# A two-layer mixer kernel: another layout of the odd mixer, and the first three slices of the first feed-forward tile by tile

**Trace summary.** The page is one execution under the profiler, slowest core; times in us unless marked ns, Lnnn a source line. Parts: engine busy times, 40 slices in busy tenths (PEclk is TensorE's granted clock), DMA queues, the critical chain, the costliest instruction groups (busy, mean ns, idle before and its releaser), DMA issues.

```text
span 2871.1 us, 46007 instructions; the slowest of 8 cores (2864.1 to 2871.1 us)
## 1 busy us (share of the span) xinstructions
PE 2656.5 (93%) x15632; PEld 1453.9 (51%) x15676; DVE 1333.0 (46%) x2353; ACT 809.7 (28%) x1551; POOL 238.7 (8%) x348
## 2 busy tenths in 40 slices
PE   5999999888888987999999999999998769999997
PEld 2555555444444442555555555555544535555554
DVE  3233244566675775242342633424567654424326
ACT  4111102331556665201102311011371452010113
POOL 0311210014001000000000000000000110000000
PEclk9999999999999997999999999999999879999999
DMA  6422322153221130213113032132362542131213
GB/s 156 79 44 51 68 38 37 8 61 56 37 46 37 21 45 1 49 22 59 34 23 59 8 56 45 23 53 41 91 156 56 92 110 41 23 60 25 39 30 119
DMA packets 106268, 150.64 MB, mean 52 GB/s; under 512 B 41120, under 2 KB 76800, under 8 KB 106032
## 3 DMA queue, kind: packets, MB, share of 16 engines
q0 software_dynamic: 50656, 92.67, 21.1%
q1 hardware_dynamic: 55392, 55.02, 6.3%
HBM read 202.87 MB, written 33.18 MB: 82 GB/s over the span
## 4 chain that ended last, share of the span: by engine, by line
PE 81%; DVE 6%; issue 5%; DMA 3%; ACT 3%; SPq 1%; DVEq 0%; ACTq 0%; POOL 0%; POOLq 0%
PE ps L506 81%; DVE arena L1447 2%; SPq L1896 1%; DMA yd_phases<-arena 1%; DVE arena L1255 1%; DVE arena L1355 0%; ACT arena L1199 0%; DMA xT<-x_kept 0%; DMA cpc<-arena 0%; DMA xT<-xT_in 0%; DVE xT L1305 0%; DMA yT<-arena 0%; DVE arena L1413 0%; ACT arena L1084 0%; DVE arena L1513 0%
## 5 line engine op out<-in xcount | busy, mean ns | idle before, releaser
L506 PE MATMUL ps<-arena,poolA 128*128 128x416 bf16 (+1 forms) x8320 | 1485.9, 340 | 31.6 <-DVE arena L1364 15.9
L506 PEld LDWEIGHTS ps<-arena,poolA 128*128 128x128 bf16 x8320 | 816.0, 98 | 679.0 <-issue 55.4
L506 PE MATMUL ps<-arena,poolB 128*128 128x416 bf16 (+3 forms) x4456 | 780.4, 332 | 37.6 <-DVE xT L1305 16.6
L1290 DVE TENSOR_TENSOR arena<-ps,arena 128x416 bf16<-128x416 f32 (+1 forms) x440 | 258.7, 588 | 953.9 <-PE ps L506 953.9
L977 ACT ACTIVATE arena<-ps 128x416 bf16<-128x416 f32 (+1 forms) x440 | 226.2, 514 | 1435.1 <-PE ps L506 1435.0
L506 PEld LDWEIGHTS ps<-arena,poolB 128*128 128x128 bf16 (+1 forms) x4456 | 414.7, 98 | 388.7 <-issue 88.1
L1279 DVE SCALAR_TENSOR_TENSOR xT<-ps,xT 128x416 f32<-128x416 f32 (+1 forms) x640 | 375.3, 587 | 206.8 <-PE ps L506 206.5
L506 PE MATMUL ps<-arena 128*128 128x512 bf16 (+8 forms) x1369 | 255.6, 298 | 62.5 <-ACT arena L1184 14.1
L506 PEld LDWEIGHTS ps<-arena 128*128 128x128 bf16 (+2 forms) x1408 | 114.4, 99 | 171.5 <-issue 138.2
L1255 DVE SCALAR_TENSOR_TENSOR arena<-xT,pv_sb,arena 128x416 bf16<-128x416 f32 (+3 forms) x280 | 170.1, 640 | 55.8 <-ACT arena L961 31.9
L1447 DVE TENSOR_REDUCE arena<-ps 128x1 f32<-128x512 f32 (+2 forms) x320 | 174.5, 600 | 19.0 <-PE ps L506 17.5
(11 more groups left out here) (123 smaller groups left out, 901.6 us busy)
## 6 DMA issues: line engine op xcount, KB each, us to landing
poolA<-wgu POOLq DMA_DIRECT2D x88, 512.0 KB, 5.6
poolB<-wd POOLq DMA_DIRECT2D x88, 256.0 KB, 9.5
xT<-xT_in SPq DMA_DIRECT2D x32, 208.0 KB, 10.7
yT<-arena SPq DMA_DIRECT2D x32, 208.0 KB, 2.1
toeplitz<-arena SPq DMA_DIRECT2D x32, 160.0 KB, 5.8
poolA<-ewa POOLq DMA_DIRECT2D x10, 512.0 KB, 9.8
xT<-toeplitz SPq DMA_DIRECT2D x4, 1280.0 KB, 19.3
x_kept<-xT SPq DMA_DIRECT2D x4, 1248.0 KB, 5.2
```

What stands on the lines that cost most here:

```text
L506: return pe.matmul(out, lhsT=lhsT, rhs=rhs, start=start, stop=stop, skip_group_check=True)
L1290: dve.tensor_tensor(out=hT[gi % 2][:, fl, t0:t0 + m], in0=PS[2 + b][:, :m], in1=sg[b][:, :m], op=ALU.mult).then_inc(*sig("h", "h", i, f, t))
```

**Starting point.**

| what | us |
|---|---|
| time, median of 3 (2876.94 to 2880.15) | 2878.62 |
| the profiled execution's own time | 2873.01 |
| its span on the slowest core | 2871.1 |
| TensorE busy in the span | 2656.5 (93%) |
| TensorE still at the norm of the last tile at the start | 47.7 |
| odd mixer, from the end of feed-forward 2 to feed-forward 3 | 2085 to 2385 |
| TensorE idle in these 300 us, by stretches | 66 |
| Gelu 128x416, bank read strided, output contiguous | 0.52 |
| Gelu 128x416, bank read contiguous, output strided | 2.0 |
| reduce of half the channel groups on VectorE | 3.2 |

**Task.**

```python
def run_trunk(x, ...):
    for l in range(DEPTH):                       # DEPTH = 2
        x = x + 0.5 * swiglu(rmsnorm(x), wg, wu, wd)      # D 1024, D_FF 2816
        h = rmsnorm(x)
        y = even_mixer(h) if l % 2 == 0 else odd_mixer(h)
        x = x + y
        x = x + 0.5 * swiglu(rmsnorm(x), wg, wu, wd)
    return rmsnorm(x)

def odd_mixer(h, ...):
    u, vv, ga, gb = jnp.split(h @ w_in, O_SPLITS, axis=-1)   # 512 columns each
    u = jax.nn.gelu(u)
    vv = layernorm(jax.nn.gelu(vv), ln_g, ln_b)
    yc = u * spatial_gate(vv, ws, bs)
    g = ga * jax.nn.sigmoid(gb)
    cd, new_cconv = causal_dwconv(g, cconv_ctx, dw)          # 31 taps
    yd = jax.nn.silu(layernorm(cd + dw_b, cn_g, cn_b))
    return jnp.concatenate([yc, yd], axis=-1) @ w_out
```

**Patch.** Gate and up projections of the first feed-forward's first three weight slices go tile by tile, and the norm of tile t + 1 stands inside tile t; GpSimd loads only two slices ahead of its constants and squares two of the eight chunks. In the odd mixer Gelu, Sigmoid, the gate product and the last residual read the banks with a stride and write contiguously. The convolution's result makes its trip back through memory as normed fp32, ahead of Silu, which then runs on four tiles a part and writes into X; the sums over channel groups are a tree of additions on GpSimd. Outs and ins of the trip move to other queues, three of the last four convolutions and the spatial gates move, and the order of the output projection is new for tiles 0 and 1.

```diff
+FIRST = 3
+
+
+def ffn_steps(i):
+
+    steps = [("gu", 0, fl, t) for t in range(5) for fl in range(FIRST)] if i == 0 else []
+    for kind, gi, fl in ffn_jobs():
+        if kind == "down":
+            steps.append((kind, gi, None, None))
+        elif i > 0 or gi > 0 or fl >= FIRST:
+            steps += [(kind, gi, fl, t) for t in range(5)]
+    return steps
+
+
...
         def yd_part(P, cc):
-            if P == 2:
-                return yd_last[:, cc]
-            return xn[:, cc, 8 * PT0[P]:8 * PT0[P] + 832].rearrange("p (s n) -> p s n", s=PH)
+            return X[:, 8 * cc:8 * cc + 8, PT0[P]:PT0[P] + PW[P]]

         def yd_tile(t, cc):
-            part = yd_part(t // 2, cc)
-            return part if t == 4 else part[:, :, 52 * (t % 2):52 * (t % 2) + 52]
+            P, n = t // 2, TT[t][1] // PH
+            return X[:, 8 * cc:8 * cc + 8, PT0[P] + 52 * (t % 2):PT0[P] + 52 * (t % 2) + n]

         def part_of(t):
             return t // 2

             return ap.rearrange("p (n s) -> p s n", s=PH)

-        SQ8 = [sq_start, sq_ffn, sq_even, sq_ffn, sq_ffn, sq_odd, sq_ffn]
+        tree = [rstd2[0], rstd2[0], rstd2[1]]
+
+        def yd_out_aps(P, i):
+
+            o, w = cd(P, 8 * i, 8), PW[P]
+            k = o.shape[2]
+            return [(yd_d[P][1024 * i + 128 * k * r:1024 * i + 128 * k * (r + 1), :].rearrange("(k p) t -> p k t", p=128), o[:, r])
+                    for r in range(o.shape[1])]
+
+        def yd_in_aps(P, cc):
+
...
-            def proj(b, w, t, src):
+            def proj(b, w, t, src, normed=None):

                 t0, n = TT[t]
                 for c in range(DC):
+                    if normed is not None:
+                        pe.wait_ge(*of("xn", normed, t, c))
                     ins = mm(PS[b][:, :n], w[:, c, :], src[:, c, t0:t0 + n], c == 0, c == DC - 1)
                 return ins

...
+                    if t == 0:
+                        pe.wait_ge(*of("load", "wgu", i, f))
+                    b = count["gu"] % 2
+                    count["gu"] += 1
+                    if f == 0 and i > 0:
+                        pe.wait_ge(*of("xn", k, t, DC - 1))
+                    take(b, ("sg", i, f, t))
+                    proj(b, w[:, 0], t, xn, 0 if f == i == 0 else None).then_inc(*sig(f"ps{b}", "gate", i, f, t))
+                    if f == i == 0 and t < 4:
+                        norm_tile(0, t + 1)
+                    take(2 + b, ("h", i, f, t))
+                    proj(2 + b, w[:, 1], t, xn).then_inc(*sig(f"ps{2 + b}", "up", i, f, t))

...
-                for t in range(5):
+                for u in range(3):
+                    conv(2, u, u)
+                one(0, 0)
+                one(1, 0)
+                squares(1, 0)
+                squares(1, 1)
+                one(0, 1)
+                one(1, 1)
+                conv(2, 3, 3)
+                squares(1, 2)
+                squares(1, 3)
+                for c in range(2, DC):
+                    one(c, 0)
+                    if c == 4:
+                        sums(2)
+                for c in range(2, DC):
+                    one(c, 1)
+                    if c == 3:
+                        squares(2, 0)
+                        squares(2, 1)
+                    if c == 5:
+                        squares(2, 2)
+                        squares(2, 3)
+                norm_tile(5, 0)
+                for t in range(2, 5):
                     for c in range(DC):
                         one(c, t)
-                        if t == 0 and c == 2:
-                            squares(1, 0)
-                            squares(1, 1)
-                        if t == 0 and c == 4:
-                            squares(1, 2)
-                            squares(1, 3)
-                        if t == 1 and c == 4:
-                            squares(2, 0)
-                            squares(2, 1)
-                        if t == 1 and c == 6:
-                            squares(2, 2)
-                            squares(2, 3)
-                    if t == 0:
-                        sums(2)
-                    if t >= 1:
-                        norm_tile(5, t - 1)
+                    norm_tile(5, t - 1)
                 norm_tile(5, 4)

             pe.wait_ge(*of("const", 7))
-            for t in range(5):
-                norm_tile(0, t)
...
+                    if i == f == 0 and t < 4:
+                        norm_rstd(0, t + 1)
+                    if i == 0 and f == FIRST - 1 and t < 3:
+                        norm_squares(0, t + 2, x_loaded, range(6))
...
-                        dst, src = uT[:, i, :, t0 // PH:(t0 + m) // PH], phases(PS[b][:, :m])
-                        if i % 2:
-                            dst, src = dst.rearrange("p s n -> p n s"), src.rearrange("p s n -> p n s")
-                        act.activation(out=dst, in_=src, func=AF.Gelu_apprx_tanh).then_inc(*sig("uT", "uT", i, t))
+                        act.activation(out=uT[:, i, :, t0 // PH:(t0 + m) // PH], in_=phases(PS[b][:, :m]), func=AF.Gelu_apprx_tanh).then_inc(*sig("uT", "uT", i, t))
...
-                    act.activation(out=sgb[b][:, :m], in_=PS[2 + b][:, :m], func=AF.Sigmoid).then_inc(*sig("sgb", "sgb", cc, t))
+                    act.activation(out=sgb[b][:, :m].rearrange("p (s n) -> p s n", s=PH), in_=phases(PS[2 + b][:, :m]),
+                                   func=AF.Sigmoid).then_inc(*sig("sgb", "sgb", cc, t))
...
+            def yd_in(P, cc):
+                act.wait_ge(*of("yd out", P, cc))
+                for dst, src in yd_in_aps(P, cc):
+                    act.dma_start(out=dst, in_=src).then_inc(*dsig(f"amv{cc}", "yd in", P, cc))
+
             def silu(P, cc):
                 w = PW[P]
-                act.wait_ge(*of("zn", P, cc))
-                for k in range(8 * cc, 8 * cc + 8):
-                    act.activation(out=X[:, k, PT0[P]:PT0[P] + w], in_=cd_one(P, k), func=AF.Silu,
-                                   scale=pv[:, PV_CNG + k:PV_CNG + k + 1],
-                                   bias=pv[:, PV_CNB + k:PV_CNB + k + 1]).then_inc(*sig("yd", "yd", P, k))
+                act.wait_ge(*of("yd in", P, cc))
+                src = cd(P, 8 * cc, 8)
+                r = src.shape[1]
+                act.activation(out=yd_part(P, cc).rearrange("p (r k) t -> p r k t", r=r), in_=src, func=AF.Silu,
+                               scale=pv[:, PV_CNG + cc:PV_CNG + cc + 1],
+                               bias=pv[:, PV_CNB + cc:PV_CNB + cc + 1]).then_inc(*sig("yd", "yd", P, cc))

             def odd_out():
                 x_ready = lambda c, t: ("pres", "yd", c, t)
                 for i in range(4):
                     square(1, i)
                 deviation(1)
-                silu(1, 0)
-                silu(1, 1)
                 mean(2)
-                silu(1, 2)
-                silu(1, 3)
                 norm_squares(5, 0, x_ready)
                 for i in range(4):
                     square(2, i)
                 deviation(2)
+                for cc in range(4):
+                    yd_in(1, cc)
+                for cc in range(4):
+                    silu(1, cc)
                 norm_rstd(5, 0)
                 norm_squares(5, 1, x_ready)
+                for cc in range(4):
+                    yd_in(2, cc)
                 for cc in range(4):
                     silu(2, cc)
                 norm_rstd(5, 1)
                 for t in range(2, 5):
...
+                        if i == 0 and f < 2 and t < 4:
+                            for c in range(4 * f, 4 * f + 4):
+                                norm_part(0, t + 1, c)
...
-                    dst = buf[:, :, off:off + pm // PH]
-                    in0, in1 = phases(PS[b][:, :pm]), phases(sgb[b][:, :pm])
-                    if cc % 2:
-                        dst, in0, in1 = [x.rearrange("p s n -> p n s") for x in (dst, in0, in1)]
-                    dve.tensor_tensor(out=dst, in0=in0, in1=in1, op=ALU.mult).then_inc(*sig("g", "g", cc, t))
+                    sg_ = sgb[b][:, :m].rearrange("p (s n) -> p s n", s=PH)
+                    dve.tensor_tensor(out=buf[:, :, off:off + pm // PH], in0=phases(PS[b][:, :pm]), in1=sg_[:, :, 0:pm // PH],
+                                      op=ALU.mult).then_inc(*sig("g", "g", cc, t))
...
-            def add_up(P, hf):
-                w = PW[P]
-                dve.wait_ge(*of("cd", P, (2 if P == 2 else 4) * (hf + 1) - 1))
-                if P > 0:
-                    dve.wait_ge(*of("s1", P - 1))
-                dve.tensor_reduce(out=ssum[hf][:, :w], in_=cd(P, 16 * hf, 16).rearrange("p r k t -> p t r k"),
-                                  axis=mybir.AxisListType.XY, op=ALU.add).then_inc(*sig("conv_dve", "sum", P, hf))
-
...
-                        x = xT[:, c, t0:t0 + n]
-                        y = PS[b][:, :n].rearrange("p (s n) -> p s n", s=PH)
-                        if c % 2:
-                            x = phases(x)
-                        else:
```

(202 more changed lines are left out.)

87 lines of the change are left out of this document (31 added, 56 removed).

**Estimate beforehand.** TensorE was taken to bind the kernel except at its start and in the odd mixer, where the change acts. From 2878.6 us, minus 20 at the start and 25 in the odd mixer gave about 2834 us, range 2808 to 2860.

**Outcome.** The kernel now needs 1.2% less time.

The changed kernel takes 2844.66 us (median of 4 runs, 2842.75 to 2848.02) where the kernel before takes 2879.39 us in the same comparison: ratio 0.9878, with a 95% interval of 0.9859 to 0.9896. That is 34.7 us less. (In some executions of the experiments the cores of one die ran at a lower clock; the ratios and the single times given there leave those executions out.)

What follows compares the result with a forecast made beforehand.

Steps and rivals of the forecast that it cites:

- 20 us at the start: First feed-forward: first projection near 19 us instead of about 50, less norms in the stream and new waits: minus 20 us.
- 25 us in the odd mixer: Odd mixer, where TensorE idles some 66 us from 2085 to 2385: 15 us before the trip, 10 at it.
- Direction and place: Whole kernel: faster with chance 0.93, the gain coming at the start and in the odd mixer.
- the work ahead of the trip through memory: Odd mixer before the trip: shorter waits behind the v rows and conv norm squares, a gain of 15 us.
- the trip, forecast as a gain: Odd mixer's trip: freed outs, earlier x and larger Silus against twice the bytes and 4 MB of weights: 10 us gained.
- the first projection starts near 19 us: Start: tile 0's x and two weight slices, 3.8 MB, take 14 us at 276 GB/s before the first projection.
- an unbroken stream: First feed-forward: a tile has 8 us of work against 6 us of loading, so the stream should run on.
- two waits: Odd mixer before the trip: 8.4 us behind the v rows and 14.1 us for the conv norm's squares count.
- ScalarE was rarely last there: Odd mixer: strided-output Gelu takes 2.0 us against 0.52 with strided bank read, but ScalarE is rarely last.
- The strongest way to the other side: fp32 trip, GpSimd's tree and loads pile up, tiles 2 and 4 wait 20 us more each: near 2895 us; slower 0.04.

**Why the prediction was right or wrong.**

The forecast was 2834 us, from 20 us at the start and 25 us in the odd mixer, and the range 2808 to 2860 us. The time is 2844.7 us. Direction and place held, and the start came out much as forecast. In the odd mixer the total came near the forecast while neither of its two terms did: the work ahead of the trip through memory gained about three times what was forecast, and the trip, forecast as a gain, cost time. That the two errors offset each other is luck.

The main cause of the gain is two separate savings of nearly the same size, the start and the odd mixer. With the new start alone in the old kernel the ratio was 0.9945, some 16 us; with the new odd mixer alone it was 0.9937, some 18 us; the product, 0.9882, is the full change's 0.9878 within the intervals (each about 0.002 either way).

The start: 16 us measured for 20 forecast, mechanism right. The step that was off is that the first projection starts near 19 us: it started at 23.3. The x of tile 0 and two weight slices, 3.8 MB, were costed at the 276 GB/s of the second 20 us, but the first 20 us moved 192 GB/s. The last chunk of tile 0 landed at 18.6 us, and its square, the statistics, and 0.73 us for each of eight normed chunks came behind it. The forecast of an unbroken stream held from 26.2 us on: the longest wait of TensorE in the rest of that feed-forward was 1.9 us.

The odd mixer before its trip through memory: 15 us forecast, 44 measured. From the first projection to the point where TensorE first waits for the second of the trip's three parts, with the same work behind it, 240.1 us became 196.4 (slowest cores; 241 and 196 by the median of the cores), though the first part's trip already cost 7.9 us of waiting there. The forecast named two waits, and both shrank: the 8.4 us in which the gate product stood behind the last v rows are 0.7, the 14.1 us for the squares of the conv norm are 3.9. What it left out is as large. TensorE also waited 24.9 us for VectorE, which took the convolution's result out of the banks, summed over channel groups and added the gate's bias; those waits are 5.6 us now, 1.5 of them for the sums on GpSimd. TensorE's idle time in the stretch fell from 50.1 to 20.5 us, and its busy time from 190.1 to 175.9 us for the same matmuls (1,478 and 1,471 records), at a granted clock of 0.96 instead of 0.87. That a stretch with fewer waits also runs at a higher clock was not in the forecast's sum. It is read from two traces; no run isolates it. The strided bank reads took 12 us off ScalarE's Gelus (20.1 to 8.0 us), but TensorE had waited only 0.5 us for those: as forecast, ScalarE was rarely last there. What each edit of the mixer is worth no run separated.

The trip through memory: 10 us forecast as a gain, 28 measured as a loss, and this is the step that failed. From the same point to the last feed-forward 55.1 us became 82.9 (54 and 80 by the median of the cores). The forecast held that outs which no longer stand behind ins, x that comes back sooner and larger Silus outweigh twice the bytes and the 4 MB of weights beside them. They did not. TensorE's waits for the trip in the changed kernel are 45.0 us, 37 of them in one nearly idle stretch, where 10.8 us had been put to the trip before. Over the whole odd mixer its idle time only fell from 63 us in 295 to 60 us in 279: nearly all of the waiting that went ahead of the trip came back at it, and the 16 us that the slowest core keeps are mostly the shorter busy time. The outs were freed only in part: in the changed kernel those of the last part still wait for the ins of the part before.

The runs show what the trip waits for. The transfers that bring its normed values back took 25.7 us each in the changed kernel. With the four weight loads put behind it they took 10.6 us, the median wait of the cores fell from 41 to 23 us and the ratio was 0.985; with the last two tiles of x put behind it instead, 15.0 us, 27 us and again 0.985, against 0.989 for the unedited kernel in a later set of runs. With both they took 6.6 us and the wait for the trip fell to 13 us, but x became the last to arrive, with one wait of 23 us and a ratio of 0.9875. So the trip is held up by the sum of what the memory engines carry in that stretch (DMA share 0.92 and 1.04 in its first 40 us, at 240 and 214 GB/s), and not by any one of them. By the ratios, delaying one pays 12 or 13 us against the unedited 0.9892 (8 or 9 against the 0.9878 of the first comparison), and delaying both loses 7 or 8 of these again. That last kernel, at 0.9875 (0.9855 to 0.9894), can't be told from the unedited one. The Trainium skill, page "DMA: Bandwidth & Descriptors", section "Queues, rings and completion order", says that each memory engine takes turns between the queues that have work for it. The trace agrees: the ins went out on a queue of their own, and still took 25.7 us where 10.6 were enough without the weights beside them.

The strongest way to the other side that was named, fp32 bytes, GpSimd's tree and the loads piling up, was half right: the loads did pile up beside the trip. What the doubled bytes cost by themselves no run separates. The tree did not pile up; TensorE waited 1.5 us for it in all.

A term that was not forecast: the even mixer, with unchanged code, took 575.3 in place of 568.6 us in the first set of runs, at a granted clock of 0.81. Without it the time would have been near 2838 us, a ratio of 0.986, an estimate from those two stage times. The later execution of the same kernel took 568.3 us for this stage, but its ratio was 0.9892 (0.9863 to 0.992) and not lower, so what the slow stage cost in the time of the slowest core stays open.

**What to carry to other kernels.**

Judge each part of a change up to a point that is the same piece of work in both kernels: a sum that comes out near the forecast can hide a term with the wrong sign. When a transfer that everything waits for is made earlier or wider, list what else the memory engines carry in that stretch and order it by when it is needed: a separate queue does not give bandwidth. Move one of the bystanders and look again at who is last; moving all of them only makes a bystander the last. And cost the first microseconds of a kernel by what its own first window moves, not by the rate of a later one.

**What the runs showed of the hardware.**

In the changed kernel's first profile the granted clock was 0.81 in a window of the even mixer in which TensorE is busy throughout (644 to 669 us of the slowest core); in the same work 1.00 was granted before the change, and in the later execution. Six of eight cores show it. The two other cores, both of the first die, do not: they had 1.00 in that window, and 0.89 and 0.92 in the one from 599 to 644 us, where the six had 0.74 to 0.79. Over a whole execution the six have a mean clock of 0.969 to 0.971 and the two 0.978 and 0.979. In the three other executions of that comparison all eight cores have 0.966 to 0.971, so they may have had the slow stretch on every core; those have no trace. In the six experiments' profiles the even mixer took 567.8 to 570.2 us by the median of the cores, within 2 us of before, so the code alone does not bring it. The Trainium skill, page "TensorE: Matmul & The Clock Gate", section "Seeing it yourself", tells of a limiter that takes a whole die to 13/16, that is 0.81. The value agrees. That it takes the whole die does not hold in this trace, where cores 0 and 1 had it and cores 2 and 3 of the same die had not.

A Gelu of 128x416 from a bank took 2.0 us with its bf16 output strided and 0.52 us with the bank read strided instead, a factor of four; VectorE's residual on fp32 took 0.91 us with x strided and 0.59 us with the bank read strided instead. The Trainium skill, page "SBUF — State Buffer", section "Door 1: The DMA port swizzle", says that accesses pay when each goes to another line of 16 bytes. The trace agrees for the SBUF side, which is the slow one here; a strided bank read cost ScalarE nothing that shows, 0.516 us.

An in of 208 KB that took 2.8 us in the kernel before took 25.7 us beside x and the weight slices, and 10.6 us beside x without the slices, though it had a queue to itself.
